# A hybrid decoder step on one core: short setup, key and query norms by head, router partial sums, an early residual tile, and ten products of the identity

### What is the reference?

```python
def l2norm(x):
    return x * lax.rsqrt(jnp.sum(x * x, axis=-1, keepdims=True) + 1e-6)
...
    h = rmsnorm(x, p['norm_mix'])
    proj = h @ p['w_in']
    ...
    q, k, v = (t.astype(f32).reshape(b, L, H_A, HD_A) for t in jnp.split(qkv, 3, axis=-1))
    q, k = l2norm(q), l2norm(k)               # 4 heads of 128 each
    ...
    kk = l2norm(heads(kc * p['rwkv_k_k']))    # 4 heads of 64
    ...
    x = x + mix
    h = rmsnorm(x, p['norm_ffn'])
    gl = (h @ p['router_group_w']).astype(f32) + p['router_group_b'].astype(f32)
    el = ((h @ p['router_expert_w']).astype(f32) + p['router_expert_b'].astype(f32))
    ...
    # top-1 of 4 groups, top-2 of its 4 experts, SwiGLU, weighted sum, final RMSNorm
```

### What does the change do?

Five things are changed together.

- Setup: only `norm_mix` is loaded by ScalarE's queue and transposed first; the other parameter rows move to SyncE's queue, behind the tiles and the second weight block, and are transposed with the states ahead of v0's last chunk. TensorE multiplies the identity by itself ten times while it has nothing else, and tile 0 is transposed ahead of the parameter rows.
- The eight query and key norms become two groups of four heads. ScalarE squares four blocks (right after q8 and q9) into `spread`, TensorE sums each head with 32 columns of ones into its own block of 32 partitions of one bank, one logarithm and one exponential serve four heads, and the factors go through DRAM and come back broadcast to 128 partitions over the squares. The key norms of RWKV keep the old form and are earlier in the list.
- Router: the 32-column weights (20 used, 12 zeros) are the stationary side, four row blocks sum side by side, ScalarE copies the 4 x 32 partial sums out, and one product with stacked identities adds and transposes them.
- The first residual tile is loaded to a place of its own before stage four; tile 8 takes tile 0's old place.
- Storage for these moves about.

```diff
                 load_w(1)
-                sp.dma_start(sguw, A["sgu_w"][0].rearrange("h t s -> t h s")).then_inc(s.sw, 16)
+                for n, (r0, r) in ROWS.items():
...
+                    if n != "norm_mix":
+                        sp.dma_start(rowtab[r0:r0 + r, :], src).then_inc(s.cs, 16)
...
+                sp.dma_start(sguw, A["sgu_w"][0].rearrange("h t s -> t h s")).then_inc(s.small, 16)
...
+                def norms_by_head(n):
+                    sp.wait_ge(s.rs, n + 1)
+                    sp.dma_start(norm_rows[n], acc[n][0:P:32, :]).then_inc(s.rs_out, 16)
+                    sp.wait_ge(s.rs_out, 16 * (n + 1))
+                    sp.wait_ge(s.rs_in, 16 * H * n)
+                    for i in range(H):
+                        sp.dma_start(spread[n][i], norm_rows[n, i].partition_broadcast(P)).then_inc(s.rs_in, 16)
...
                     load_w(j)
                     if b == "c2":
                         decays_in()
-                    if b == "c0":
+                    if b == "c3":
+                        norms_by_head(0)
+                    if b == "c6":
+                        norms_by_head(1)
+                    if b == "c7":
                         to_instances("A", 1, LcA, invA)
...
+                def norm_chunk(n, c):
...
+                    if n < 2:
+                        for i, r in enumerate(BLOCKS):
+                            last = pe.matmul(ps[r, b, 0:CH], m.ones[:, 0:32], spread[n][i][:, x], start=True, stop=True)
+                    else:
+                        last = pe.matmul(ps[:, b, 0:CH], m.blk64[:], sq[:, x], start=True, stop=True)
+                    last.then_inc(s.nrm, 1)
...
                 pe.wait_ge(s.ident, 1)
-                pe.wait_ge(s.rows, 16 * nrow_dmas)
-                pe.transpose(ps[:, 3, 0:NROWS], rowtab, m.ident[0:NROWS, 0:NROWS]).then_inc(s.setupT, 1)
-                for i in range(4):
+                for k in range(10):
+                    pe.matmul(ps[:, 2, 0:P], m.ident[:], m.ident[:], start=True, stop=True)
+                scaled_tile(0)
+                pe.wait_ge(s.rows, 16)
+                pe.transpose(ps[:, 3, 0:KD], rowtab[0:KD], m.ident[0:KD, 0:KD]).then_inc(s.setupT, 1)
+                for i in range(1, 4):
                     scaled_tile(i)
...
+                steps = {("c2", 0): [part(0, 0, 1)], ("c2", 1): [part(0, 2)], ("c2", 2): [part(1, 0, 1)], ("c3", 0): [part(1, 2)],
+                         ("c6", 0): [part(2, 0, 1)], ("c6", 1): [part(2, 2)], ("c6", 2): [near_grams_a],
+                         ("c7", 1): [part(3, 0, 1)], ("c7", 2): [part(3, 2)],
...
-                    act.dma_start(rowtab[r0:r0 + r, :], src).then_inc(s.rows, 16)
-                act.dma_start(cs_in, A["state_gdn_conv"].rearrange("o b j c -> (o b j) c")).then_inc(s.cs, 16)
-                act.dma_start(hp_in, A["state_rwkv_shift"][0]).then_inc(s.cs, 16)
+                act.dma_start(rowtab[0:KD, :], A["norm_mix"].rearrange("o (r p) -> (o r) p", p=P)).then_inc(s.rows, 16)
                 act.preload_act_table_set(LNEXP)
...
+                def squares(n):
+                    act.wait_ge(s.shift_out, 32)
+                    act.wait_ge(s.rows_out, 16)
+                    act.wait_ge(s.vout, 3)
+                    for i, j in enumerate(heads_of[n]):
+                        last = act.activation(spread[n][i], qkv[:, j, :], ACT.Square)
+                    last.then_inc(s.sq, 1)
...
                 def normed(n):
+                    dve.wait_ge(s.rs_in, 64 * (n + 1))
+                    for i, j in enumerate(heads_of[n]):
+                        dve.scalar_tensor_tensor(qkv[:, j, :], qkv[:, j, :], HA ** -0.5 if j < 4 else 1.0, spread[n][i],
+                                                 ALU.mult, ALU.mult).then_inc(s.nrm_done, 1)
...
         sp.dma_start(g.qkv[:, 0:KD, 0:D], A["w_out"][0].rearrange("(k p) d -> p k d", p=P)).then_inc(early.w, 16)
+        sp.dma_start(x_first[:], A["x_prompt"][0, 0:P]).then_inc(early.x0, 16)
...
                         for k in range(4 * a, 4 * a + 4):
-                            last = pe.matmul(ps[0:n, logit_bank(i), 0:W], h2T[u][:, k, 0:n], wr[:, k, :], start=(k == 0), stop=(k == KD - 1))
+                            last = pe.matmul(ps[BLOCKS[k % 4], logit_bank(i), 32:32 + n], wr[:, k, :], h2T[u][:, k, 0:n], start=a == 0, stop=a == 1)
...
+                def logits(i):
+                    n = rows(i)
+                    pe.wait_ge(s.lpc, i + 1)
+                    pe.matmul(ps[0:n, logit_bank(i), 0:W], part[:, 0:n], m.id32[:, 0:W], start=True, stop=True).then_inc(s.lg, 1)
...
+                def parts_out(i):
+                    n = rows(i)
+                    act.wait_ge(s.lp, i + 1)
+                    act.wait_ge(s.lg, i)
+                    act.activation(part[:, 0:n], ps[:, logit_bank(i), 32:32 + n], ACT.Copy).then_inc(s.lpc, 1)
...
-                dve.wait_ge(s.x0, 16)
+                dve.wait_ge(pre.x0, 16)
                 residual(0, 0)
```

More of the change, by code:

```diff
@@ L55 @@
 NROWS = _at
-SEMS = """ident masks wgz sguS rows cs sw small samp_w x0 x1 x2 x3 x4 x5 x6 x7 x8 rstd dg xT hT vec setupT sgT sgTd shT shc shift_out
+SEMS = """ident masks wgz sguS rows cs small samp_w x0 x1 x2 x3 x4 x5 x6 x7 x8 rstd dg xT hT vec setupT sgT sgTd shT shc shift_out rs_out rs_in
 w0 w1 pj ev vT vc var vr vn mix vout rows_out conv silu tails out_c sq nrm nrm_ln rs nrm_done mixd drv kr kc gate_pe gate_act gate_dve gco bk zt zte
@@ L66 @@
 ROWS_SLOT, SLOTS, RING = 32, 96, 4
+RESIDUAL_AT, ROUTE_SIZE = 2496, 448
 SPARE = ROWS_SLOT * RING
@@ L253, in build @@
         shift_order = [int(b[1:]) for b in order if b[0] == "c"]
-        norms = [4, 5, 6, 7, None, None, 0, 1, 2, 3]
+        heads_of = [range(4, 8), range(4)]
         at = {b: n for n, b in enumerate(order)}
@@ L295, in build @@
                             gcum=gcum, kdf=kdf, gl_all=gl_all, glS=glS)
-        early = sems("pre_", "zz z s w out final".split())
+        x_first = place("residual_first", RESIDUAL_AT + NT * D, P, D)
+        early = sems("pre_", "zz z s w x0 out final".split())
         prompt_sems = Names(**{n: nc.alloc_semaphore(name="tp_" + n) for n in PROMPT_SEMS})
-        prompt = prompt_stage(place, LATE, nc, A, O, prompt_sems, s, at["z3"] + 1, early, ps, m, g, gc_rows, near_inv)
+        prompt = prompt_stage(place, LATE, x_first, nc, A, O, prompt_sems, s, at["z3"] + 1, early, ps, m, g, gc_rows, near_inv)
         with nc.Block() as block:
@@ L317, in _ @@
                 load_w(1)
-                sp.dma_start(sguw, A["sgu_w"][0].rearrange("h t s -> t h s")).then_inc(s.sw, 16)
+                for n, (r0, r) in ROWS.items():
+                    src = A[n]
+                    if n == "gdn_conv_w":
+                        src = src.rearrange("o j (b p) -> (o j b) p", p=P)
+                    elif n == "rwkv_r_k":
+                        src = src.rearrange("o (r a) n -> (o r) (a n)", a=2)
+                    else:
+                        src = src.rearrange("o (r p) -> (o r) p", p=P)
+                    if n != "norm_mix":
+                        sp.dma_start(rowtab[r0:r0 + r, :], src).then_inc(s.cs, 16)
+                sp.dma_start(cs_in, A["state_gdn_conv"].rearrange("o b j c -> (o b j) c")).then_inc(s.cs, 16)
+                sp.dma_start(hp_in, A["state_rwkv_shift"][0]).then_inc(s.cs, 16)
+                sp.dma_start(sguw, A["sgu_w"][0].rearrange("h t s -> t h s")).then_inc(s.small, 16)
                 for dst, src in (
@@ L435, in columns @@
                     last.then_inc(s.pj, 1)
[L437 to L444, removed]
+                def norm_chunk(n, c):
+                    if c == 0:
+                        pe.wait_ge(s.sq, n + 1)
+                    if 3 * n + c >= 2:
+                        pe.wait_ge(s.nrm_ln, 3 * n + c - 1)
+                    b, x = 6 + (n + c) % 2, slice(c * CH, c * CH + CH)
+                    if n < 2:
+                        for i, r in enumerate(BLOCKS):
+                            last = pe.matmul(ps[r, b, 0:CH], m.ones[:, 0:32], spread[n][i][:, x], start=True, stop=True)
+                    else:
+                        last = pe.matmul(ps[:, b, 0:CH], m.blk64[:], sq[:, x], start=True, stop=True)
+                    last.then_inc(s.nrm, 1)
                 def last_tokens(half):
@@ L487, in _ @@
                 pe.wait_ge(s.vec, 2)
-                pe.wait_ge(s.cs, 32)
+                pe.wait_ge(s.cs, 16 * (len(ROWS) + 1))
+                pe.transpose(ps[:, 3, 352:352 + NROWS], rowtab, m.ident[0:NROWS, 0:NROWS])
                 for b in range(12):
@@ L497, in _ @@
                 columns("v1")
-                pe.wait_ge(s.sw, 16)
+                pe.wait_ge(s.small, 16 * 11)
                 for h in range(H):
@@ L517, in gate_columns @@
                 def gate_columns():
-                    pe.wait_ge(s.small, 16 * 10)
+                    pe.wait_ge(s.small, 16 * 11)
                     pe.wait_ge(s.vout, 3)
@@ L565, in part @@
                 def part(n, *cs):
```

(137 more changed lines are left out.)

52 lines of the change are left out of this document (12 added, 40 removed).

### What did one profiled run look like?

One profiled execution on the slowest core, in us unless ns is written; L12 is line 12 of the kernel. 1 busy time (PEld: TensorE's weight loads), 2 busy tenths in 40 slices (PEclk: granted clock), 3 DMA queues, 4 the chain that ended last, 5 costly groups with the idle time before them and its releaser, 6 DMA issues. The chain is left out here.

```text
span 1327.1 us, 30955 instructions
## 1 busy us (share of the span) xinstructions
PE 1235.1 (93%) x12565; PEld 848.5 (64%) x12565; DVE 466.8 (35%) x1137; ACT 360.1 (27%) x836; POOL 525.2 (40%) x785
## 2 busy tenths in 40 slices
PE   6999999999989898999998999977999999999990
PEld 6666666665656567778784555455777777777770
DVE  3124643342367622555543112162222222222223
ACT  4003112233354333564542312211111111111114
POOL 7000000020183034688753030104666666666662
PEclk9899999999989998999998999978999999999995
DMA  7011111130202210000045412268999899799838
GB/s 199 21 44 33 33 32 33 32 64 22 65 17 65 56 37 16 22 14 18 22 143 161 145 64 93 74 198 311 343 316 375 269 340 335 238 340 335 258 53 277
DMA packets 138695, 182.73 MB, mean 138 GB/s; under 512 B 37120, under 2 KB 85751, under 8 KB 138602
## 3 DMA queue, kind: packets, MB, share of 16 engines
q1 hardware_dynamic: 121656, 160.29, 35.9%
q0 software_dynamic: 15936, 20.57, 7.5%
q10 hardware_dynamic: 1010, 0.55, 0.2%
HBM read 152.09 MB, written 29.28 MB: 137 GB/s over the span
## 5 line engine op out<-in xcount | busy, mean ns | idle before, releaser
L426 PE MATMUL ps<-hT,w_in 128*128 128x352 f32 (+1 forms) x1296 | 401.6, 469 | 0.8 <-DVE conv_state_T L873 0.8
L426 PEld LDWEIGHTS ps<-hT,w_in 128*128 128x128 f32 x1296 | 248.9, 193 | 141.6 <-issue 7.7
L2798 POOL DMA_INDIRECT sum_rows<-slot_out,scatter_rows x76 | 121.5, 1599 | 38.9 <-POOL scatter_rows L2797 26.1
L2837 PE MATMUL ps<-qkv,slot_T 128*32 128x256 f32 x1920 | 111.8, 384 | 9.0 <-DVE slot_T L2924 8.2
L2924 DVE TENSOR_TENSOR slot_T<-slot_raw_T,vecs 128x256 f32<-128x256 f32 x75 | 32.4, 431 | 214.8 <-PE ps L2837 214.8
L2837 PEld LDWEIGHTS ps<-qkv,slot_T 128*32 128x32 f32 x1920 | 75.8, 111 | 38.8 <-issue 10.2
L2775 POOL DMA_INDIRECT gathered<-h_rows,gather_rows x79 | 83.7, 1059 | 21.6 <-issue 12.5
L2881 ACT ACTIVATE slot_silu<-ps 128x128 f32<-128x128 f32 x77 | 21.5, 279 | 226.2 <-PE ps L2837 224.0
L2837 PE MATMUL ps<-cb,slot_T 128*32 128x256 f32 x1408 | 80.6, 379 | 0.0
L2837 PEld LDWEIGHTS ps<-cb,slot_T 128*32 128x32 f32 x1408 | 55.5, 110 | 20.5
L2887 ACT ACTIVATE slot_out<-ps,slot_weights 128x256 f32<-128x256 f32 x76 | 36.0, 474 | 112.2 <-PE ps L2848 112.2
(11 more groups left out here) (651 smaller groups left out, 2071.3 us busy)
## 6 DMA issues: line engine op xcount, KB each, us to landing
w_in<-in_w_in SPq DMA_DIRECT2D x28, 512.0 KB, 4.0
qkv<-in_expert_w_gate SPq DMA_DIRECT2D x6, 2048.0 KB
qkv<-in_expert_w_up SPq DMA_DIRECT2D x6, 2048.0 KB
qkv<-in_expert_w_down SPq DMA_DIRECT2D x6, 2048.0 KB
cb<-in_expert_w_gate SPq DMA_DIRECT2D x5, 2048.0 KB
cb<-in_expert_w_up SPq DMA_DIRECT2D x5, 2048.0 KB
zg<-in_expert_w_down SPq DMA_DIRECT2D x5, 2048.0 KB
third_w_down<-in_expert_w_down SPq DMA_DIRECT2D x5, 2048.0 KB
```

The source lines that it names most:

```text
L426: last = pe.matmul(pbank(b)[:, c, 0:n], w[:, k, :], hT[:, k, c * CH:c * CH + n], start=(k == 0), stop=(k == KD - 1))
L2798: pool.indirect_dma_start(quarter_sums, bass.IndirectOffsetOnAxis(ap=sidx[:, r:r + 1], axis=0), y[r][:], None, compute_op=ALU.add).then_in ...
L2837: last = pe.matmul(gu_bank[c4[c], 0:2 * QF].rearrange("p (x b d) -> p x b d", x=2, d=32), xT[:, k, :], of_quarter(by_block[u][k], c), star ...
```

### How fast was the old version?

| | before |
|---|---|
| median of 3 executions | 1327.95 us (1325.1 to 1327.99) |
| profiled execution: time / span | 1328.84 us / 1327.1 us |
| TensorE busy | 1235.1 us, 93% |
| VectorE / ScalarE / GpSimd busy | 466.8 / 360.1 / 525.2 us |
| mean granted TensorE clock | 0.964 |
| TensorE busy from 0 to 42 us | 30.5 us |
| TensorE busy from 290 to 462 us | 160.1 of 172 us |
| TensorE busy from 714 to 880 us | 157.1 of 166 us |
| TensorE busy from 880 to 1327 us | 398.0 of 447 us |

### What happened to the run time?

Run time went down by 2.4%.

| | before | after |
|---|---|---|
| median of 4 executions | 1327.97 us (1325.1 to 1328.47) | 1296.09 us (1293.93 to 1297.81) |
| ratio, 95% interval | | 0.9763 (0.9743 to 0.9784) |
| span of the profiled execution | 1327.1 us | 1294.9 us |
| TensorE busy | 1235.1 us | 1216.8 us |
| mean granted TensorE clock | 0.964 | 0.966 |

The time lies 5 us above the predicted 1291 us and inside the range. TensorE works its list in order, so the starts of the same products in both traces divide the gain by place. In the rows PE is TensorE, PEld its weight loads, DVE VectorE, ACT ScalarE and POOL GpSimd; L and a number is a line of the kernel.

What follows compares the result with a forecast made beforehand. TensorE, busy 93% of the span and working its list in order, was taken to set the end; 14 + 8 + 8 + 4 + 4 = 38 us less gave about 1290, predicted as 1291 us, range 1279 to 1305.

Steps and rivals of the forecast that it cites:

- Norms, 14 us of products forecast: Query and key norms: 48 full-width instructions, 17.7 us busy, become 48 of 32 columns, 3.8 us in all: 14 us fewer.
- credit of 12 us for old waits on squares: Norms: TensorE waited 10.0 us for squares and chunks after ran longer; squares now come early, credited 12 us.
- charge of 4 us for new ones on the DRAM round trips: Norms: 4 us charged for new waits on the round trips through DRAM and on the last factors.
- Router, 8 us forecast: Router products with 32 columns side by side: 9 us fewer over nine tiles, 1 us returned for the last tile's extra copy.
- Residual, 4 us forecast: Residual: the 3.5 us wait goes, with part of the slow chunk after it: 4 us.
- Start, 4 us forecast: Start: fewer queued small loads give about 3 us, identity products maybe 1 to 2, later transposition returns 1: 4 us taken.
- The expert stage only moves: Expert stage: it should only move, with no gain counted for it in the sum.
- The way to a slower end: Round trips hold SyncE's queue, weight blocks come late, c6, c7 and what follows stall some 45 us: about 1335 us.

### Why the prediction came out right, and where its steps missed

The kernel got faster by 31.9 us (1327.97 to 1296.09 us, ratio 0.9763); 38 were forecast, with 1291 us and a range of 1279 to 1305. The main cause is that TensorE, which is busy 94% of the span and works in order, has less to do and waits less: between block c2 of the input projection and the recurrence its busy time fell by 14.0 us and its idle time by 3.7, and in the output stage the router's products went from 16.0 to 9.1 us of busy time. Both kinds of products were tried alone: with the group sums of the norms put back to full width the kernel took 1301.95 us, with the old router 1303.6 us; without the products of the identity it took 1298.9 us. What the vanished waits, the shorter queue of loads and the early residual tile gave is read from the traces by place; none of these was undone alone.

- **Norms, 14 us of products forecast: mis-sized.** By place, that is from the start of a set of instructions to the start of what follows, a norm's three undisturbed sums took 1.78 us of TensorE's time before, 14.2 us for eight; the two groups now take 4.7 us. That is about 9.5 us, not 14. The forecast subtracted busy times of groups (17.7 and an estimated 3.8 us), which count the end of each set that the next instruction already overlaps (1.35 us busy, 1.18 by place, for the sums of two chunks) and the slower sums behind two of the old waits. The Trainium skill, in "TensorEngine Tiling (Array Packing)", Overview, gives up to 4 times for a side of 32 or less. The first set took 4.73 us with the sums put back to full width and 1.32 at quarter width, 3.6 times.
- **Norms, credit of 12 us for old waits on squares and charge of 4 us for new ones on the DRAM round trips: this step failed in both halves, and its balance came out by luck.** The old waits were not for squares. They ended with ScalarE's logarithms, which stood behind ScalarE's copies at two places, at one of them with a table load, and behind VectorE's multiplication for the norm before at the third. They were worth more than 12 us: 10.0 us of standing still, and about 6.1 us by which the instructions right behind them ran longer (chunks of 5.85 and 6.62 us from start to start instead of 4.73, two chunks of 11.16 instead of 9.47, at granted clocks of 0.81, 0.71 and 0.85; the sums before them for the rest). The new wait was 6.9 us at one place, with 1.3 us more in the chunk behind it, and 1.2 us stood at c1. The 6.9 us had nothing to do with DRAM: the group's logarithms stood in ScalarE's list behind q11's Silu, a table load and an exponential. With the products two chunks later the wait was gone and the kernel took 1287.77 us, 8.3 us less. The two errors nearly met: besides the 9.5 us of products, idle time fell by 3.7 us and instructions that no longer run behind a wait at a lower clock gave about 4.5, together 8.2 us where the forecast had 8.
- **Router, 8 us forecast: right.** With the old router alone the stage from the first transposition of the sample tokens to the last ranks of the router took 165.5 us instead of 158.2, 7.3 us.
- **Residual, 4 us forecast: 0.3 to 0.9 us came.** Up to the second group of the output projection the stage took 12.8 us instead of 13.6; of the 7.7 us won over the whole stage, the router leaves 0.3. The load was early as forecast, but VectorE's sum stood behind its own preparations, which ended at 697.5 us; TensorE still waited 2.3 us and its next eight instructions took 5.9 us (5.6 before the change). About 1 us of these preparations is one scaling of 128 x 128, which took 1.48 us instead of 0.45 and ended at 695.60 us, 0.08 us after a clear on GpSimd. With the sum put ahead of the preparations the wait went and the stage took 155.3 us. The step took the releaser in the list of waits for the only one and didn't look at what VectorE had to do just ahead of it; it also laid the slow chunk to the wait, and without the wait that chunk still took 5.4 us, at a granted clock of 0.68.
- **Start, 4 us forecast: 5.1 us, but divided otherwise.** I gave 3 us to the shorter queue of loads and, from no row, 1 to 2 to the identity products, less 1 for the later transposition. Without the products v0's third chunk starts at 40.4 us, 1.5 us sooner than before the change; with them at 36.8 us. Tile 0 ran at 128 ns an instruction behind them and at 234 ns without (2.05 and 3.75 us for 16). The Trainium skill, in "TensorE: Matmul & The Clock Gate", Part 1, says that the lower clock is TensorE's state at rest and that activity releases it; these durations agree, though the granted clock in the rows reads 1.00 in both starts.
- **The expert stage only moves: right.** From the last ranks to the end it takes 445.6 us after 446.3.
- **The way to a slower end, SyncE's queue holding back the weight blocks: did not happen.** No product of c6, c7 or c0 waited for a weight.

That the sum came near is in part luck: the products were too large by about 4.5 us, the residual by 3 and the router by 0.7, the start too small by 1, another 1.1 us came from v0's third chunk, which took between 6.3 and 7.8 us in these kernels, and the two errors in the waits cancelled.

### What carries over to other kernels?

To price products on an in-order engine, subtract starts of neighbours in the timeline, not busy times of groups. Look up what the line named as a releaser does: here it was the logarithm and not the square, and with the squares taken early a wait of 6.9 us for logarithms still stood there. When work is moved to an earlier place in one engine's list, read what the engine that must answer has in its own list just ahead of the answer: here 6.9 us of TensorE's time stood behind ScalarE's Silu, table load and exponential, and 2.3 us behind VectorE's clears and row indices. Moving a few lines took away the first, and 8.3 us with it. In this kernel most waits on TensorE cost more than their length: behind waits of 2.0, 4.0, 4.1 and 6.9 us the next chunks ran 1.1 to 1.9 us longer, at granted clocks of 0.71 to 0.85. But a slow chunk behind a wait need not be the wait's doing, as the output projection's first chunk shows, and behind the 1.2 us at c1 the granted clock read 1.00 (377.70 to 387.24 us).

### What did the runs show of the hardware that was not expected?

A few cheap products while TensorE has nothing else were worth more than the rest of the shortened start: 3.6 us by the trace at v0's third chunk, 2.8 us by the medians, against 1.5 us that are left without them.

A tiny VectorE copy took nearly as long as a large GpSimd instruction. The changed kernel's VectorE:

```profile
274.22 1.65 DVE L947 COPY conv_tails<-pre 128x3 f32<-128x3 f32 x1 [9.11 <-ACT pre L702]
```

and its GpSimd:

```profile
273.94 1.91 POOL L412 TENSOR_TENSOR near_decay_A<-near_decay_A,gcum 128x1024 f32<-128x1024 f32 x1 [128.28 <-DMA near_decay_A<-log_decay_rows]
```

Three columns, a median of 0.17 us over its twelve uses, here took 1.65 us and ended at 275.87 us, 0.02 us after GpSimd's instruction. The Trainium skill, in "SBUF — State Buffer", Terms, calls the port pair that the two share an exclusive lock held for the whole instruction; this row agrees. In the kernel before the same copy took 1.36 us and ended at 281.76 us, again 0.02 us after GpSimd's instruction. It lies on q11's convolution, and so on the way to the 6.9 us wait, but it is no cost of the change.
